# Bringing a decoder layer's weight chunks from two queues instead of one

### Which function is being tuned?

```python
h = rms_norm(x, mix_norm_w)
proj = h @ w_in
aq, ak, av, mq, mk, mv, mo, mi, mf, ga, gm = jnp.split(proj, offsets, axis=-1)
...
y = (jax.nn.sigmoid(ga + merge_b[0]) * (attn @ w_attn_branch)
     + jax.nn.sigmoid(gm + merge_b[1]) * (hm @ w_mlstm_branch))
x = x + y @ w_out
x = x + peer_ffn(rms_norm(x, ffn_norm_w), peer_w_query, peer_keys_1, peer_keys_2,
                 peer_w_down, peer_w_up)
```

### Which lines change?

Lower halves (0) are still issued from SyncE's queue. Upper halves (1) are issued from ScalarE's queue, by `load(n)` at fixed places among ScalarE's other instructions. Each issue waits for the ring place with the same conditions as before.

```diff
+        def free_place(eng, n):
+
+            if n >= RING:
+                old = CHUNKS[n - RING]
+                if old[0] in KV:
+                    u = 2 * KV_ORDER.index(old) + 2
+                    eng.wait_ge(S("lo_dve"), u)
+                    eng.wait_ge(S("lo_pool"), u)
+                else:
+                    eng.wait_ge(S("own_done"), OWN_ORDER.index(old) + 1)
+
+        def fetch_half(eng, n, i):
+            eng.dma_start(ring[:, n % RING, UE * i:UE * i + UE], a["weights"][n, i]).then_inc(S("raw%d_%d" % (n % RING, i)), 16)
...
         def _(sp):
             def chunk(n):
...
-                for i in range(2):
-                    sp.dma_start(ring[:, n % RING, UE * i:UE * i + UE], a["weights"][n, i]).then_inc(
-                        S("raw%d_%d" % (n % RING, i)), 16)
+                free_place(sp, n)
+                fetch_half(sp, n, 0)
...
+            def load(n):
+                free_place(act, n)
+                fetch_half(act, n, 1)
+
+            load(0)
             act.wait_ge(S("eps_ready"), 1)
             A(rb2[:, 0:1], eps[:], ACT.Sqrt)
             for k in range(KD):
                 act.wait_ge(S("x_weighted"), k + 1)
                 A(xhi[:, k, :], xw[:, k, :], ACT.Copy).then_inc(S("x_hi"), 1)
+            for n in range(1, RING):
+                load(n)
...
             hi(2)
             hi(3)
+            load(6)
             to_turn("mq")
+            load(7)
             hi(4)
...
             hi(5)
+            load(8)
...
             hi(7)
+            load(9)
...
             to_turn("aq")
+            load(10)
...
             root("kss", pscale, bank("kss"))
+            load(11)
             root("qss", qn[:, 2, :], bank("qss")[:, 0:PAIRS * OWN])
             to_turn("mo")
+            load(12)
...
             to_turn("ga", 0)
+            load(13)
...
             to_turn("ga", 1)
+            load(14)
             to_turn("gm", 0)
+            load(15)
...
             to_turn("gm", 1)
+            load(16)
...
             to_turn("wab")
+            load(17)
...
             to_turn("wmb")
+            load(18)
```

### What did one profiled run look like?

The page is one execution under the profiler, slowest core; times in us unless marked ns, Lnnn a source line. Parts: engine busy times, 40 slices in busy tenths (PEclk is TensorE's granted clock), DMA queues, the critical chain, the costliest instruction groups (busy, mean ns, idle before and its releaser), DMA issues.

```text
span 237.8 us, 4481 instructions; the slowest of 8 cores (235.6 to 237.8 us)
## 1 busy us (share of the span) xinstructions
PE 147.2 (62%) x1848; PEld 103.7 (44%) x1848; DVE 142.3 (60%) x343; ACT 55.9 (23%) x108; POOL 72.1 (30%) x62
## 2 busy tenths in 40 slices
PE   0579999599999986978756370055653333323323
PEld 0279999499789876836644050011110000000000
DVE  1735499999579645151269019888885556345543
ACT  2490615417820322170020030211110000000000
POOL 2069453453620000000226623035876416000000
PEclk9979999999999998699997766555555555555555
DMA  6999999999999999999999999999999999999950
GB/s 172 290 343 331 339 321 350 336 349 343 349 338 347 325 322 329 321 349 335 349 340 338 338 303 347 347 346 339 339 336 346 321 342 349 313 343 342 329 189 25
DMA packets 11387, 76.15 MB, mean 320 GB/s; under 512 B 1696, under 2 KB 1856, under 8 KB 2408
## 3 DMA queue, kind: packets, MB, share of 16 engines
q1 hardware_dynamic: 6616, 42.32, 53.0%
q0 software_dynamic: 4752, 33.56, 41.6%
HBM read 75.74 MB, written 0.13 MB: 319 GB/s over the span
## 4 chain that ended last, share of the span: by engine, by line
DMA 38%; PE 31%; DVE 15%; issue 9%; ACT 3%; POOL 1%; SPq 1%; DVEq 0%; ACTq 0%; POOLq 0%
DMA ring<-in_experts,vm 25%; PE kv L874 10%; DMA mkbuf<-in_keysT 9%; PE own L922 5%; PE kv L876 5%; DMA ring<-in_weights 4%; PE kv L922 4%; DVE ring L838 3%; DVE mkbuf L559 3%; DVE wlo L477 2%; PE kv L1105 1%; POOL ring L343 1%; ACT whi L388 1%; PE kv L1088 1%; ACT whi L367 1%
## 5 line engine op out<-in xcount | busy, mean ns | idle before, releaser
L1105 PE MATMUL kv<-ring,vm 128*32 128x256 f32 x256 | 34.6, 631 | 58.6 <-DVE vm L828 58.6
L838 DVE SCALAR_TENSOR_TENSOR ring<-ring,xT 128x1024 f32<-128x1024 f32 x32 | 39.1, 1223 | 22.1 <-DMA ring<-in_experts,vm 22.1
L343 POOL DMA_INDIRECT ring<-in_experts,vm x31 | 34.8, 1123 | 42.4 <-PE kv L1105 26.3
L1105 PEld LDWEIGHTS kv<-ring,vm 128*32 128x32 f32 x256 | 7.4, 140 | 85.2 <-issue 85.2
L293 POOL TENSOR_TENSOR wlo<-ring,whi 128x704 fp32r<-128x704 f32 x8 | 17.9, 2236 | 28.2 <-ACT whi L367 15.5
L922 PE MATMUL own<-ring,hbuf 128*32 128x128 f32 x512 | 19.9, 304 | 9.0 <-issue 8.8
L465 ACT ACTIVATE vm<-vm 128x1 f32<-128x1 f32 x32 | 6.5, 203 | 72.6 <-DVE ring L838 72.6
L922 PEld LDWEIGHTS own<-ring,hbuf 128*32 128x32 f32 x512 | 16.5, 122 | 10.5 <-issue 10.0
L477 DVE TENSOR_TENSOR wlo<-ring,whi 128x1344 fp32r<-128x1344 f32 x8 | 14.9, 1861 | 5.7 <-ACT whi L367 3.5
L329 POOL TENSOR_TENSOR xT<-hbuf,rb 128x256 f32<-128x256 f32 x4 | 2.8, 726 | 50.7 <-DVEq L734 50.7
L828 DVE TENSOR_SCALAR vm<-con,vm 128x32 f32<-128x32 f32 x32 | 12.5, 392 | 8.7 <-ACT vm L465 8.7
(11 more groups left out here) (225 smaller groups left out, 244.4 us busy)
## 6 DMA issues: line engine op xcount, KB each, us to landing
ring<-in_weights SPq DMA_DIRECT2D x38, 1024.0 KB, 20.0
xT<-in_xT SPq DMA_DIRECT2D x2, 512.0 KB, 5.0
mkbuf<-in_keysT SPq DMA_DIRECT2D x1, 1024.0 KB, 21.5
ring<-in_experts,vm POOLq DMA_INDIRECT x33, 25.0
out<-nat SPq DMA_DIRECT2D x1, 128.0 KB, 1.7
angles<-in_angles SPq DMA_DIRECT2D x2, 32.0 KB, 19.0
con<-in_con SPq DMA_DIRECT2D x1, 56.0 KB, 18.8
vec<-in_vec SPq DMA_DIRECT2D x1, 39.0 KB, 4.4
```

The source lines that it names most:

```text
L343: P.indirect_dma_start(gring[:, slot, :], None, a["experts"], bass.IndirectOffsetOnAxis(ap=expert[:, grp, k:k + 1], axis=0)).then_inc(S("r ...
L838: V.scalar_tensor_tensor(out=down, in0=down, scalar=1.0, in1=xrep, op0=ALU.mult, op1=ALU.mult, accum_out=dots[:, i:i + 1]).then_inc(S("dot ...
L1105: last = mm(acc[OWN * j:OWN * j + OWN, :], spread[:, i % 2, :], gring[:, slot, at:at + D // GH], start=False, stop=i == GATHERS - 1)
```

### What were the times without the change?

| | before |
|---|---|
| median of 3 runs | 239.7 us (239.44 to 240.14) |
| profiled execution, its own time | 239.72 us |
| its span, slowest core | 237.8 us |
| spans of the 8 cores | 235.6 to 237.8 us |
| busy: TensorE, VectorE, ScalarE, GpSimd | 147.2, 142.3, 55.9, 72.1 us |
| moved by DMA | 76.15 MB, mean 320 GB/s |
| queue of the direct transfers (weights and others) | 42.32 MB |
| queue of the gathers | 33.56 MB |

### What was predicted before the run?

Transfers were taken as the limit: 76 MB need 224 us at 340 GB/s, a sum the change leaves alone. It expected no change: 239.7 us, 8 times in 10 between 238.2 and 242.4.

### Faster or slower?

The edit cost 0.70% of the run time.

The changed kernel takes 241.81 us (median of 4 runs, 241.52 to 242.13) against 239.57 us; the ratio is 1.0070, with a 95% interval of 1.0041 to 1.0100. Timed again later, side by side with other kernels, it took 241.43 us against 239.33, ratio 1.0097 (1.0069 to 1.0125). So it is slower, by about 2 us or a little under 1%. The ratios compare fast runs alone, leaving out those in which the cores of one die show a lower clock, and they are not quotients of the medians (here 1.0094).

The account below looks back on a forecast made before the run.

Parts of the forecast that it names:

- the transfers are the limit: Where the change acts, DMA engines are busy for 1.00 from 48 to 72 us at 343 GB/s; transfers limit, not the issuing queue.
- two queues are no faster than one: From 120 to 137 us, expert rows on a second queue beside the last chunks: 336 GB/s, against 343 with one queue.
- a backlog of at least 13 us: Ring transfers wait behind it, never under 13.1 us to landing; halves and TensorE a few us late eat it, not the end.
- the first half would land about 3 us late: At the start, chunk 0's second half runs beside x, so its first half lands about 3 us later; later stages absorb that.
- The way to the other side: Keys share bandwidth with ScalarE's halves, land 3 us later; first gather passes the weights' end, engines idle, about 243 us; slower 0.32.

### Why was the prediction right and wrong?

The main cause of the slowdown is the order of arrival. The two queues feed the same 16 DMA engines and share their rate, so bytes that are needed later, in the emptier queue, overtake bytes that are needed sooner in the fuller one. What waits for the overtaken bytes then issues its own transfers late, and the DMA engines stand idle. Their work is the same with and without the change, 226.6 us in the mean of the eight cores; the idle time grew from 10.0 to 11.4 us, between 70 and 100 us and between 122 and 150 us.

The later stretch is the plainer case. With only the last two upper halves (2 MB) moved to ScalarE, the keys, issued before them, landed at 124.9 to 127.5 us instead of 119.0 to 121.0, the first gather came after the end of the weights, the engines idled 3.9 to 7.3 us around 130 us and the kernel took 245.16 us instead of 239.63. In the full change the same overtaking is milder, since ScalarE's queue has a backlog of its own by then (keys 121.6 to 125.3 us); putting these two halves back gave 0.65 to 1.1 us of the 2.1. The rest comes from the filling of the ring: with only chunks 0 to 5 split, the kernel took 240.56 us, 0.9 more than before.

Point by point:

- The prediction said that the transfers are the limit and that two queues are no faster than one. That held: 343 GB/s from 48 to 72 us with either, and the same 76.15 MB. The Trainium skill says in "DMA: Bandwidth & Descriptors", section "Issuing engines are not separate DMA queues", that transfers of all issuing engines run on the same 16 DMA engines and interleave. The equal rate here agrees with that.
- It said that ScalarE's late issues and a late TensorE would eat a backlog of at least 13 us and not reach the end. This step failed: the backlog was mis-sized. The 13.1 us was a time from issue to landing, which holds the transfer's own 3 us, and it was not the shortest: the chain held a half chunk for 9.50 us, and chunk 12's lower half, issued at 77.5 us on core 0 before the change, landed at 88.9, after 11.4 us. When it was issued, the last half ahead of it landed 8.4 us later (85.9 us). Even that overstates what can be lost. In the changed kernel chunk 12 went out at 79.7 to 82.8 us, before that moment, and the engines ran short all the same:

```profile
78.00:84.00 6.00, 6.00 (x99) 5.55 (x97) 5.41 (x8) 1.25 (x2) 0.00 (x0) 1.00 0.77 265
84.00:90.00 6.00, 6.00 (x160) 5.00 (x158) 3.85 (x12) 1.41 (x5) 0.00 (x0) 1.00 0.86 270
```

These lines are of core 4, which issued chunk 12 at 82.6 us. Its DMA engines do not run out together: at 83 us 5 of the 16 were still at work, and the last half ahead landed at 84.9. The packets of chunk 12 began at 84.8, 2.1 us after its issue. In the six profiles of kernels in which chunk 0's upper half comes from ScalarE's queue, the nine cores that issued chunk 12 before 80 us idled at most 0.4 us between 70 and 100 us, and the thirteen that issued it from 82 us on idled 1.0 to 5.1. Before the change it was issued at 77.0 us in the mean. So, as an estimate from these issue times, the backlog could absorb about 3 us, and not 13.

- It also took the backlog as one line, and it was two. Chunk 3's lower half landed at 36.9 to 38.3 us instead of 31.0 to 32.4, behind upper halves that nobody needed yet. With chunk 0's upper half returned to SyncE's queue it landed at 40.7 to 44.0, and the kernel took 242.89 us, though TensorE began on time.
- It said that the first half would land about 3 us late and that later stages absorb that. With chunk 0's upper half moved alone, it landed 3.7 us late in the mean, TensorE began 2 to 5 us late, and the time was 239.56 us against 239.52. That is right, but by a narrow margin: chunk 12 then went out at 80.6 us in the mean, just where the gaps begin.
- The way to the other side was named rightly in its mechanism: keys 3 us later, the first gather late, idle engines, about 243 us. The keys landed 3.3 us later in the mean and the first gather was issued 2.9 us later. It did not have to come behind the end of the weights for that: it was issued 2.7 to 4.2 us before the last of them landed (before the change 4.0 to 9.4 us), and its first packets began 1.8 to 2.3 us after its issue. The prediction gave slower a chance of 0.32 and no change more, since it held the backlog to be large enough.

TensorE's clock is a rival cause for the gap near 80 us, as a spell at the lower clock also delays chunk 12. It does not explain the change: cores 0, 2 and 6 of the changed kernel had the full granted clock from 24 to 82 us and still issued chunk 12 at 79.8, 81.2 and 80.9 us, later than any core before (76.2 to 77.5), with gaps of 0.1, 1.1 and 0.9 us. It does add to the spread: the longest gap with chunk 0 alone moved, 3.5 us, and one of 3.7 us with chunks 0 to 5 moved are those of cores whose granted clock was 0.86 from 48 to 72 us.

With the last two upper halves alone moved, they landed 10 and 4 us, on the slowest core, before keys that had been issued ahead of them on the other queue. The sharing rule is stated in the Trainium skill, "DMA: Bandwidth & Descriptors", section "Queues, rings and completion order": each DMA engine takes its queues in turn, packet by packet. The early halves agree with it.

One thing stays open: how the loss in the filling of the ring divides between the late start of TensorE, the lower halves that were overtaken, and the clock. With chunk 0 alone moved, cores idled 0.0 to 3.5 us (mean 0.9) between 70 and 100 us and the median did not move; with chunks 0 to 5 moved it was 0.1 to 5.1 (mean 2.0) and cost 0.9 us. Both profiles are of executions slower than their kernel's median (240.54 against 239.56 us, 242.63 against 240.56), and in each the core with the longest gap was the slowest. So the gaps are not free where they occur, but the gaps of a median execution are not known.

### What carries over to other kernels?

Where the DMA engines are already busy all the time, a second queue brings no rate; it only changes the order of arrival. One queue is a statement of order: keep transfers that gate something on the queue in the order of need, and let nothing that is needed later out on an emptier queue beside them. Do not take the time from issue to landing for slack. Even the time until the last queued byte lands is too much, since some engines ran out earlier here and new packets began 2.1 us after their issue: 13 us by the first measure and 8.4 us by the second were, by estimate, about 3 us.

### What did the hardware show that was not expected?

An empty queue overtakes far. With only the last two upper halves on ScalarE's queue, the first of them, issued at 104.4 us, landed at 116.2, 11.8 us later, while the keys, issued at 100.9 us on the other queue, needed 25.6 us. Moving these 2 MB cost 5.5 us.
